# Seven block products for eight in a feed-forward's first map, with the weight sums on GpSimd

### What does this kernel compute?

```python
D_FF = ((-(-8 * D_MODEL // 3)) + 255) // 256 * 256        # 2816
...
    x = x + g1 * (jnp.sum(gates * up, axis=2) @ w_o)
    h2 = rmsnorm(x, norm2_g) * (1.0 + sc2) + sh2
    a, b = jnp.split(h2 @ w_ffn_in, 2, axis=-1)
    return x + g2 * ((jax.nn.silu(a) * b) @ w_ffn_out)
```

### What was edited?

In 20 of the 22 pairs of each layer the first map is made by a Winograd form of Strassen's scheme: the pair's weights are a 2 x 2 of blocks (two chunks, two halves of k), the activations a 2 x 2 (two halves of k, two token halves), and seven block products of 4 k steps x 3 matmuls of 320 columns replace eight: 84 matmuls for 96. The two first pairs of a layer stay plain.

GpSimd makes the four sums of weight quarters of a pair in three additions (2 x 512, 512 and 512 columns in each of 128 partitions). Seven weight blocks of 512 columns are split into high part and remainder, 3,584 columns for 2,048. VectorE makes four forms of the activations once per layer, and ScalarE and VectorE split them. VectorE combines the seven products out of PSUM in four additions, and ScalarE copies the first product out. The hidden chunks are handled in four groups (6, 6, 5 and 5 pairs), each with an outward map of its own into x, instead of two. Weight rows have four landing places with a semaphore each; buffers, PSUM banks and the places of the partial sums for the next layer's modulation change with it.

The diff, cut to its core (sync engine, TensorE, ScalarE, GpSimd, VectorE in turn). In the names of slots `GA` holds A11 and S1, `GB` S2 and S4, `GC` S3 and A12, `G3` A22; `f_hi` and `f_lo` count their parts, `prod[n]` the finished products, `s_made` GpSimd's sums.

```diff
+GROUPS = (6, 6, 5, 5)
+NG = len(GROUPS)
+PLAIN = 2
+B11, B21, B22, B12, B_T1, B_T2, B_T3 = range(7)
+B_T4 = B12
+T_ORDER = (B_T1, B_T3, B_T2, B_T4)
...
+        BANK = {1: 0, 2: 1, 6: 2, 7: 3, 5: 4, 3: 2, 4: 1}
...
+                for g, n in enumerate(GROUPS):
+                    for i in range(2, n):
+                        if g == 0 and i - 2 < PLAIN:
+                            sy.wait_ge(o_lo, plain_item(l, i - 2, 1) + 1)
+                        else:
+                            sy.wait_ge(f_lo[G3], fast(l, g, i - 2) + 1)
+                        pair_weight(l, g, i)
...
+            def seventh(n, w, q, form):
+                for k in range(HK):
+                    for i, (wi, ai) in enumerate(((0, 0), (0, 1), (1, 0))):
+                        at_ = q * HW + k * P
+                        mm = pe.matmul(product_bank(n), slot[w][:, wi, at_:at_ + P], HF[:, form, ai, k, :],
+                                       start=k == 0 and i == 0, stop=k == HK - 1 and i == 2)
+                mm.then_inc(prod[n], 1)
+            def pair(l, g, i):
+                n = fast(l, g, i)
+                first, top = i == fast_pairs(g)[0], n == l * FAST
+                def forms(j):
+                    if top:
+                        pe.wait_ge(t_lo, 4 * l + j)
+                def p1():
+                    pe.wait_ge(f_lo[GA], n + 1)
+                    if not first:
+                        pe.wait_ge(p1_copied, n)
+                    elif g == 0:
+                        pe.wait_ge(pl_a, (l + 1) * PLAIN)
+                    else:
+                        pe.wait_ge(x_made, x_done(l, g - 1, KD - 2))
+                    seventh(1, GA, 0, B11)
+                def p2():
+                    pe.wait_ge(f_lo[GC], n + 1)
+                    if not top:
+                        pe.wait_ge(c21_made, n)
+                    seventh(2, GC, 1, B21)
+                def p6():
+                    pe.wait_ge(f_lo[GB], n + 1)
+                    if not first:
+                        pe.wait_ge(c12_made, n)
+                    elif g == 0:
+                        pe.wait_ge(pl_b, (l + 1) * PLAIN)
+                    else:
+                        pe.wait_ge(x_made, x_done(l, g - 1, KD - 1))
+                    forms(3)
+                    seventh(6, GB, 0, B_T2)
+                def p5():
+                    if not first:
+                        pe.wait_ge(u3_made, n)
+                    forms(1)
+                    seventh(5, GA, 1, B_T1)
+                p1()
+                if first:
+                    p5()
+                    p6()
+                    p2()
+                else:
+                    p2()
+                    p6()
+                    p5()
+                seventh(7, GC, 0, B_T3)
+                pe.wait_ge(u2_made, n + 1)
+                seventh(3, GB, 1, B22)
+                pe.wait_ge(f_lo[G3], n + 1)
+                forms(4)
+                seventh(4, G3, 0, B_T4)
...
+            def ga_hi(l, g, i):
+                n, q = fast(l, g, i), parity(g, i)
+                act.wait_ge(s_made, 3 * n + 1)
+                slot_free(l, g, i, 5, plain_item(l, PLAIN - 1, 0), 6)
+                high(GA, a11_s1(q))
...
+            def pair_act(l, g, i):
+                pairs = fast_pairs(g)
+                if i != pairs[0]:
+                    gated(l, g, i - 1)
+                elif g:
+                    gc_hi(l, g, i)
+                g3_hi(l, g, i)
+                p1_copy(l, g, i)
+                if i != pairs[0]:
+                    hidden_hi(l, g, i - 1)
+                if i != pairs[-1]:
+                    ga_hi(l, g, i + 1)
+                    gc_hi(l, g, i + 1)
+                    gb_hi(l, g, i + 1)
+                else:
+                    out_hi(l, g, 0)
+                    out_hi(l, g, 1)
...
+        @block.gpsimd
+        def _(po):
+            def sums_first(l, g, i):
+                n, q = fast(l, g, i), parity(g, i)
+                if n:
+                    po.wait_ge(f_lo[GC], n)
+                for h in range(2):
+                    r, fills = FILLS["f", l, G0[g] + i, h]
+                    po.wait_ge(ld_row[r], 16 * fills)
+                a21 = a_part(q, 2).rearrange("p (o k) -> p o k", o=1).to_broadcast([P, 2, HW])
+                po.tensor_tensor(s3_s1(q), a11_a22(q), a21, ALU.add).then_inc(s_made, 1)
+            def sums_second(l, g, i):
+                n, q = fast(l, g, i), parity(g, i)
+                po.wait_ge(s_made, 3 * n + 1)
+                if n:
+                    po.wait_ge(f_lo[GB], n)
+                po.tensor_tensor(s2_s4[:, 0, :], a_part(q, 2), a_part(q, 0), ALU.add).then_inc(s_made, 1)
+            def sums_third(l, g, i):
+                n, q = fast(l, g, i), parity(g, i)
+                po.wait_ge(s_made, 3 * n + 2)
+                po.tensor_tensor(s2_s4[:, 1, :], s2_s4[:, 0, :], a_part(q, 1), ALU.add).then_inc(s_made, 1)
+            for l in range(L):
+                for g in range(NG):
+                    for i in fast_pairs(g):
+                        sums_first(l, g, i)
+                        sums_second(l, g, i)
+                        sums_third(l, g, i)
...
+            def low(w, n, landed):
+                ve.wait_ge(f_hi[w], n + 1)
+                hi, lo = [slot[w][:, i, :] if w == G3 else slot[w][:, i, :].rearrange("p (a k) -> p a k", a=2) for i in range(2)]
+                ve.tensor_tensor(lo, landed, hi.bitcast(F32), ALU.subtract).then_inc(f_lo[w], 1)
+            def ga_lo(l, g, i):
+                q = parity(g, i)
+                low(GA, fast(l, g, i), a11_s1(q))
...
+            def with_p1(l, g, i):
+                n, k = fast(l, g, i), (G0[g] + i) % 2
+                ve.wait_ge(p1_copied, n + 1)
+                ve.wait_ge(prod[2], n + 1)
+                ve.wait_ge(prod[6], n + 1)
+                ve.tensor_tensor(side[k], two_products(2, 6), broadcast(hid[k][:, 0, :]), ALU.add).then_inc(u2_made, 1)
+            def with_u2(l, g, i):
+                n, k = fast(l, g, i), (G0[g] + i) % 2
+                ve.wait_ge(prod[7], n + 1)
+                ve.wait_ge(prod[5], n + 1)
+                ve.wait_ge(u2_made, n + 1)
+                ve.tensor_tensor(hid[k], two_products(7, 5), broadcast(side[k][:, 1, :]), ALU.add).then_inc(u3_made, 1)
+            def with_w(l, g, i):
+                n, k = fast(l, g, i), (G0[g] + i) % 2
+                ve.wait_ge(prod[3], n + 1)
+                ve.wait_ge(u3_made, n + 1)
+                far = 3 if k == 0 else 59
+                ve.tensor_tensor(two[k][:, 1:far + 1:far - 1, :], two_products(3, 7), broadcast(hid[k][:, 1, :]), ALU.add)\
+                    .then_inc(c12_made, 1)
+            def with_u3(l, g, i):
+                n, k = fast(l, g, i), (G0[g] + i) % 2
+                ve.wait_ge(prod[4], n + 1)
+                ve.wait_ge(u3_made, n + 1)
+                ve.tensor_tensor(hid[k][:, 0, :], product_bank(4), hid[k][:, 0, :], ALU.add).then_inc(c21_made, 1)
+            def gate_product(l, g, i):
+                n, k = fast(l, g, i), (G0[g] + i) % 2
+                ve.wait_ge(silu_made, n + 1)
+                ve.wait_ge(c21_made, n + 1)
+                ve.scalar_tensor_tensor(out=hid[k], in0=hid[k], scalar=-1.0, in1=side[k],
+                                        op0=ALU.mult, op1=ALU.mult).then_inc(h_prod, 1)
...
+            def pair_dve(l, g, i):
+                pairs = fast_pairs(g)
+                second, more = i != pairs[0], i != pairs[-1]
+                if second:
+                    with_u3(l, g, i - 1)
+                    gb_lo(l, g, i)
+                    gate_product(l, g, i - 1)
+                elif g:
+                    out_residual(l, g - 1, KD - 1)
+                    gc_lo(l, g, i)
+                g3_lo(l, g, i)
+                with_p1(l, g, i)
+                if second:
+                    hidden_lo(l, g, i - 1)
+                if more:
+                    ga_lo(l, g, i + 1)
+                else:
+                    out_lo(l, g, 0)
+                with_u2(l, g, i)
+                if more:
+                    gc_lo(l, g, i + 1)
+                else:
+                    out_lo(l, g, 1)
+                with_w(l, g, i)
...
-                for ff, out, n, f0, sg in ((FF_A, OUT_A, FA, 0, S_GA), (FF_B, OUT_B, FB, FA, S_GB)):
-                    def hidden(i, s):
-                        weight_lo(behind(l, ff, i, 0))
-                        ve.wait_ge(lin[1], 1 + l * PER_DR + D0[ff] + i + 1)
-                        ve.wait_ge(drained[0], 1 + l * PER_DR + D0[ff] + i + 1)
-                        ve.tensor_tensor(halves(tmp[:, s, :]), lp[1][:, :, 0:TH], halves(tmp[:, 2 + s, :]), ALU.mult)\
-                            .then_inc(drained[1], 1)
-                        weight_lo(behind(l, ff, i, 1))
-                        ve.wait_ge(drained[1], 1 + l * PER_DR + D0[ff] + i + 1)
-                        ve.wait_ge(a_hi, ah + HI0[sg] + i + 1)
```

(244 more changed lines are left out.)

549 lines of the change are left out of this document (374 added, 175 removed).

### Where does the old version spend its time?

How to read it: one execution, slowest core, us unless ns; L and a number is a source line. 1 busy time by engine, 2 the same in 40 slices (tenths; PEclk the granted TensorE clock), 3 DMA queues, 4 the chain that set the end, 5 groups by cost and what they waited for, 6 DMA issues and landing times. The chain is left out here.

```text
span 2254.6 us, 36583 instructions
## 1 busy us (share of the span) xinstructions
PE 2187.5 (97%) x15289; PEld 2065.9 (92%) x15289; DVE 1068.8 (47%) x1832; ACT 694.9 (31%) x1058; POOL 0.2 (0%) x4
## 2 busy tenths in 40 slices
PE   8999999999999999999999999999999999999998
PEld 7988888889989899999989888888899899999997
DVE  5755655664455532223357265556644522322233
ACT  4223444443232221122232244444422322212221
POOL 0000000000000000000000000000000000000000
PEclk9999999999999999999999999999999999999998
DMA  6742411113324322122346234111133122212221
GB/s 255 280 148 96 128 52 48 56 48 117 136 70 158 121 82 80 58 74 83 140 145 228 85 106 117 45 58 59 48 113 140 57 75 74 93 56 75 74 79 70
DMA packets 70277, 227.24 MB, mean 101 GB/s; under 512 B 6800, under 2 KB 14608, under 8 KB 70032
## 3 DMA queue, kind: packets, MB, share of 16 engines
q1 hardware_dynamic: 70160, 225.59, 29.8%
HBM read 217.57 MB, written 6.55 MB: 99 GB/s over the span
## 5 line engine op out<-in xcount | busy, mean ns | idle before, releaser
L659 PE MATMUL lp<-H,wr 128*128 128x320 f32 x8928 | 1371.5, 311 | 16.8 <-DVE wr L1399 7.4
L659 PEld LDWEIGHTS lp<-H,wr 128*128 128x128 f32 x8928 | 1315.7, 188 | 47.0 <-issue 33.6
L1399 DVE TENSOR_TENSOR wr<-wst,wr 128x1024 fp32r<-128x1024 f32 (+2 forms) x232 | 317.9, 1370 | 323.8 <-ACT wr L1105 322.7
L1105 ACT ACTIVATE wr<-wst 128x1024 fp32r<-128x1024 f32 (+2 forms) x232 | 271.9, 1172 | 486.2 <-PE lp L659 415.1
L659 PE MATMUL lp<-G,wr 128*128 128x320 f32 x2112 | 311.1, 309 | 1.1 <-DVE wr L1399 1.1
L659 PEld LDWEIGHTS lp<-G,wr 128*128 128x128 f32 x2112 | 309.9, 188 | 2.2 <-issue 2.2
L659 PE MATMUL lp<-BR,wr 128*128 128x320 f32 x960 | 163.3, 316 | 8.5 <-DVE wr L1399 6.6
L1419 DVE SCALAR_TENSOR_TENSOR x<-lp,mod,x 128x128 f32 (+1 forms) x144 | 54.5, 434 | 230.2 <-PE lp L659 230.2
L659 PEld LDWEIGHTS lp<-BR,wr 128*128 128x128 f32 x960 | 145.5, 190 | 15.9 <-issue 11.6
L1601 DVE SCALAR_TENSOR_TENSOR acc<-sm,cds,acc 128x1024 f32<-128x1024 f32 x98 | 119.6, 1279 | 16.5 <-DMA sm<-adb 16.4
L1757 DVE TENSOR_TENSOR tmp<-lp,tmp 128x640 f32<-128x640 f32 x44 | 36.3, 824 | 166.5 <-PE lp L659 166.5
(11 more groups left out here) (166 smaller groups left out, 1255.4 us busy)
## 6 DMA issues: line engine op xcount, KB each, us to landing
wst<-wff SPq DMA_DIRECT2D x88, 512.0 KB, 3.6
wst<-wgu SPq DMA_DIRECT2D x64, 640.0 KB, 3.9
sm<-adb SPq DMA_DIRECT2D x28, 1024.0 KB, 6.6
wst<-win SPq DMA_DIRECT2D x24, 512.0 KB, 4.3
wst<-wfa SPq DMA_DIRECT2D x16, 768.0 KB, 4.2
bt<-bias SPq DMA_DIRECT2D x32, 320.0 KB, 3.2
wst<-wfb SPq DMA_DIRECT2D x16, 640.0 KB, 3.9
adae<-adb SPq DMA_DIRECT2D x8, 1024.0 KB, 15.5
```

Of the source, the lines that this page charges most:

```text
L659: mm = pe.matmul(out[:, h, 0:TH], w[wi], act[:, ai, k, h * TH:(h + 1) * TH], start=first and i == 0, stop=last and i == 2)
L1105: act.activation(high, landed, ACT.Copy).then_inc(w_hi[s], 1)
L1399: ve.tensor_tensor(low, landed, high, ALU.subtract).then_inc(w_lo[s], 1)
```

### What were the times without the change?

| | |
|---|---|
| time, median of 3 runs (lowest, highest) | 2256.74 us (2254.01, 2258.25) |
| span of the profiled execution | 2254.6 us |
| PE (TensorE matmuls) busy | 2187.5 us, 97% |
| PEld (weight loads, which overlap the matmuls) busy | 2065.9 us, 92% |
| DVE (VectorE) busy | 1068.8 us, 47% |
| ACT (ScalarE) busy | 694.9 us, 31% |
| POOL (GpSimd) busy | 0.2 us, 0% |
| mean granted clock of TensorE | 0.988 |

### Faster or slower?

New time over old: 0.9653, so faster.

The changed kernel takes 2179.15 us (median of 4 runs, 2176.3 to 2180.78) against 2256.68 us before: a ratio of 0.9653, 95% interval 0.9639 to 0.9667, or 77.5 us less. The forecast was 2202 us with a range of 2185 to 2240; the direction was right, the gain was larger than forecast, and the time lies under the range.

The account below looks back on a forecast made before the run. The prediction took TensorE's matmuls to bound the kernel: 2257 us, less 70 us for fewer matmuls, plus 15 us given back, made 2202 us, range 2185 to 2240.

Parts of the forecast that it names:

- the count of matmuls: Feed-forward on TensorE: 84 matmuls for 96 in 40 pairs, at 0.146 us each, claimed 70 us less.
- I give back about 15 us: Added time for four outward-map entries per layer instead of two, activation forms at the start, short VectorE waits: about 15 us.
- VectorE at 8.8 of 12.3 us per pair: Changed pairs: VectorE's remainders 4.3, sums out of PSUM 2.9, product and activation remainder 1.6 us, beside TensorE's 12.3 us.
- The rival: Changed pairs: GpSimd's additions stop VectorE throughout, a pair takes 16.2 us and the kernel 2345 us; chance 5%.
- the forecast's case for slower: Changed pairs: GpSimd needs 7.4 us, three times VectorE's 2.5, all added to VectorE's 8.8 us; chance 5%.

### Why was the prediction right in direction and too timid in size?

The main cause is the count of matmuls, as forecast. The kernel's feed-forward was bound by TensorE before, 684 matmuls in 100 us at a granted clock of 1.00 (2.4 GHz), and it still is. The changed feed-forward has 240 matmuls less in each layer; at 0.1465 us that is 70 us, and with one of the seven products made twice, 96 matmuls a pair again, 67.8 us came back (2246.96 for 2179.15 us).

The forecast was 2257 - 70 + 15 = 2202 us, 23 us too long. Two steps failed. The first made the forecast too long by 15 us; but without it 2187 us would have been forecast, still inside the range of 2185 to 2240, and it is the second that took the time under the range.

- **"I give back about 15 us" for entries, activation forms and short waits of VectorE: measured about nothing.** In layer 1 the feed-forward is 35.1 us shorter, all of the 35.2 us that 240 matmuls are worth. TensorE idled 0.7 us ahead of the 3,360 matmuls of the seven products and 0.0 us ahead of the outward maps. All idle time of TensorE in that layer's feed-forward is 1.4 us, for 1.2 us before. The forecast had VectorE at 8.8 of 12.3 us per pair, and then charged for waits that it had not found in any order of the work. VectorE's instructions of a pair measured 10.3 us, 1.3 us of the difference by GpSimd's additions, and still TensorE hardly waited for them: that the work is more did not make it late for its user.
- **A gain was put at nothing: about 8 us in layer 0.** In the kernel before, VectorE waited 12.06 us to overwrite a sum that TensorE had yet to take, with a weight remainder behind that wait in its queue; TensorE idled 5.22 us for it and then lost 2.15 us more, with a mean granted clock of 0.79 (of the levels 1.2 and 2.4 GHz) over the 12 us after the idle stretch. The change makes those sums elsewhere, and layer 0 gains 43.4 us where the arithmetic gives 35.2; another wait, 1.1 us for a late landing of weights, went too. The clue was in the profile before, in a window of layer 0, and the rows that the forecast was worked from are of layer 1 alone; TensorE was busy for 74.8 of 80 us there at a clock of 0.96 (length, busy PE, PEld, DVE, ACT, POOL, clock, DMA share, GB/s):

```profile
720.00:800.00 80.00, 74.78 (x505) 73.94 (x505) 43.72 (x41) 18.97 (x23) 0.00 (x0) 0.96 0.35 118
```

Two runs bear it out. With one product made twice, so that the count of matmuls is that of before, the new arrangement is still 6 to 14 us faster than the kernel before; and the kernel before with only these sums begun two pairs later took 2249.19 for 2257.56 us, though its profile shows only 4.0 us of it in that block, since two shorter waits came up. That the move removes a wait is shown; how the 8 us split among its parts is not settled.

The rival, that GpSimd's additions stop VectorE and make the kernel slower, was rightly given little. GpSimd takes 5.8 us per pair for the sums, 2.2 times VectorE's 2.6 us, and lengthens VectorE's instructions by 1.3 us per pair; the forecast's case for slower wanted 7.4 us and a complete exclusion. Only instructions with both inputs in SBUF were stretched (a 512-column remainder from 683 to 1,398 ns), and those that read PSUM stayed at 818 ns, those that ran beside a GpSimd addition too. By the Trainium skill ("SBUF — State Buffer", Who interferes with whom) it is VectorE's instructions with two SBUF inputs that contend with a GpSimd instruction that reads SBUF, and those with at most one do not; the traces agree by these two durations. The exclusion was not complete in its effect: of 40 gate products, also with two SBUF inputs, one took 3.03 us and the others, 23 of them beside an addition too, at most 0.83 us. The Trainium skill ("GPSIMD Engine Reference", Elementwise — side-by-side cycle accounting) has 4,497 ns for one addition of 2,048 float32 columns. The three additions here, of 2,048 columns together and beside a busy VectorE, measured 5.8 us in the mean and 2.34 + 1.27 + 1.29 = 4.9 us at their shortest, and the measurement decides.

GpSimd was not needed for the gain. With the sums in VectorE's queue the kernel took 2180.18 us for 2179.15 us, no difference that can be told: VectorE spends 2.6 us on the sums and is spared the 1.3 us of hold-up. In a less careful order the same work cost 22.6 us (2201.79 us): 13.8 us in eight waits of TensorE where sums stood ahead of the one combination that the next pair's product needed, and 8.0 us in products that took longer.

### What carries over to other kernels?

When one engine is dense, price a change by its count on that engine, and charge a give-back only for a wait that can be named (which instruction is late for which user, and by how much): here 15 us were charged without one, and none came. Look in every layer's windows for waits that the change removes by accident; a stretch below full busy share in one layer only is such a sign. An instruction that waits for another engine held up all that stood behind it in its queue, here for 12.06 us, so what the busiest engine needs next goes ahead of it. Moving two sums at the start of each group of pairs in VectorE's queue was worth 21.6 us, from 2201.79 to 2180.18 us; the choice of the engine that makes the sums was worth nothing that can be told.

### What was not expected of the hardware?

A float32 addition on GpSimd of 512 columns took 1.27 us at the least and 1.63 to 1.75 us in the median, of 1,024 columns 2.34 and 2.42 us, against 0.69 and 1.22 us on VectorE. VectorE's instructions of two SBUF inputs were held up by it for up to 2.2 us at a time: one gate product took 3.03 us, beside an addition of 1,024 columns that took 3.48 us, where 0.81 us is the median.
